# Queries and attention output ordered by token modulo 16, and value products split into 64-weight halves of a PSUM bank

**Profile.** How to read it: one execution, slowest core, us unless ns; L and a number is a source line. 1 busy time by engine, 2 the same in 40 slices (tenths; PEclk the granted TensorE clock), 3 DMA queues, 4 the chain that set the end, 5 groups by cost and what they waited for, 6 DMA issues and landing times.

```text
span 3940.2 us, 80742 instructions; the slowest of 8 cores (3911.1 to 3940.2 us)
## 1 busy us (share of the span) xinstructions
PE 3722.6 (94%) x31168; PEld 2217.0 (56%) x31168; DVE 1715.1 (44%) x2713; ACT 1680.7 (43%) x2573; POOL 184.3 (5%) x216
## 2 busy tenths in 40 slices
PE   5898899999989989999989998999999998999997
PEld 4666645644656664654466665474446666546444
DVE  3355522443545542254345553244343555224435
ACT  3366632521246662432225665252122666415213
POOL 0000000000000000000000000000010000000000
PEclk8999999999999989999999998999999999999999
DMA  5433223223452222322443322222254233232224
GB/s 136 93 74 82 53 33 43 36 29 49 80 111 61 61 63 35 41 33 33 59 105 75 76 61 52 36 38 33 33 66 117 61 75 73 33 43 34 33 33 118
DMA packets 443456, 236.16 MB, mean 60 GB/s; under 512 B 204624, under 2 KB 438480, under 8 KB 443088
## 3 DMA queue, kind: packets, MB, share of 16 engines
q0 software_dynamic: 216448, 109.07, 21.8%
q1 hardware_dynamic: 226640, 121.93, 10.8%
HBM read 306.48 MB, written 33.55 MB: 86 GB/s over the span
## 4 chain that ended last, share of the span: by engine, by line
PE 89%; DMA 7%; DVE 1%; ACT 1%; issue 1%; POOL 0%; SPq 0%; DVEq 0%; ACTq 0%; POOLq 0%
PE ps L170 88%; DMA arena<-vd 5%; DMA arena<-w_in 2%; ACT arena L508 1%; DVE arena L749 1%; PE ps L229 1%; DVE arena L724 0%; DMA arena<-x 0%; PE ps L502 0%; DMA out<-arena 0%; PE ps L402 0%; POOL arena L979 0%; DVE arena L896 0%; DVE arena L773 0%; SPq L984 0%
## 5 line engine op out<-in xcount | busy, mean ns | idle before, releaser
L170 PE MATMUL ps<-arena 128*128 128x512 bf16 (+5 forms) x30880 | 3675.9, 294 | 164.2 <-DMA arena<-vd 70.7
L170 PEld LDWEIGHTS ps<-arena 128*128 128x128 bf16 (+1 forms) x30880 | 2176.6, 111 | 1661.4 <-issue 407.6
L508 ACT ACTIVATE arena<-ps 128x512 bf16<-128x512 f32 (+3 forms) x1760 | 1300.8, 751 | 1987.8 <-PE ps L170 1924.1
L724 DVE TENSOR_TENSOR arena<-ps,arena 128x512 bf16<-128x512 f32 (+3 forms) x800 | 529.4, 673 | 938.4 <-PE ps L170 864.3
L724 DVE TENSOR_TENSOR arena<-arena 128x1024 bf16<-128x1024 bf16 (+2 forms) x1028 | 626.2, 622 | 439.6 <-ACT arena L508 420.7
L798 DVE CAST arena<-ps 128x512 bf16<-128x512 f32 x256 | 177.0, 692 | 523.0 <-PE ps L170 523.0
L508 ACT ACTIVATE arena<-arena 128x512 f32<-128x512 f32 (+4 forms) x528 | 263.5, 533 | 151.9 <-DVE arena L724 126.6
L979 POOL DMA_DIRECT2D arena<-w_in x144 | 126.2, 879 | 2482.6 <-PE ps L170 2378.1
L896 DVE SCALAR_TENSOR_TENSOR arena<-arena,ps 128x512 bf16<-128x512 bf16 x128 | 87.9, 687 | 67.3 <-ACT arena L508 67.3
L749 DVE SCALAR_TENSOR_TENSOR arena<-arena 128x512 bf16<-128x512 f32 (+1 forms) x160 | 107.6, 745 | 14.3 <-ACT arena L508 14.3
L767 DVE CAST arena<-ps 128x512 bf16<-128x512 f32 x64 | 43.8, 689 | 137.7 <-PE ps L170 137.7
(11 more groups left out here) (15 smaller groups left out, 84.0 us busy)
## 6 DMA issues: line engine op xcount, KB each, us to landing
arena<-w_in POOLq DMA_DIRECT2D x144, 512.0 KB, 7.3
arena<-vd SPq DMA_DIRECT2D x96, 768.0 KB, 9.8
vd<-arena SPq DMA_DIRECT2D x128, 192.0 KB, 2.0
arena<-w_o POOLq DMA_DIRECT2D x32, 512.0 KB, 5.7
arena<-x SPq DMA_DIRECT2D x16, 512.0 KB, 13.7
arena<-w_pb POOLq DMA_DIRECT2D x16, 512.0 KB, 5.6
arena<-w_pa POOLq DMA_DIRECT2D x16, 512.0 KB, 6.2
out<-arena SPq DMA_DIRECT2D x16, 512.0 KB, 6.4
```

The lines of the kernel that those rows point to most:

```text
L170: return eng.matmul(out, lhsT=lhsT, rhs=rhs, start=start, stop=stop, skip_group_check=True)
L508: return eng.activation(out=out, in_=in_, func=func, scale=scale)
L724: return eng.tensor_tensor(out=out, in0=a, in1=b, op=op)
```

**Timings so far.**

| what | value |
|---|---|
| time, median of 3 runs | 3945.34 us (3935.06 to 3956.91) |
| the profiled execution: its own time / span of its slowest core | 3941.72 us / 3940.2 us |
| TensorE matmuls busy | 3722.6 us, 94% of the span, 31168 instructions |
| VectorE / ScalarE busy | 1715.1 us (44%) / 1680.7 us (43%) |
| share of the chain that ended last: TensorE / DMA | 89% / 7% |
| loads of values (vd), 96 of them | 768 KB each, median 9.8 us from issue to landing |
| mean granted TensorE clock, cores 0 to 7 | 0.967 to 0.973 |

**Reference program.**

```python
DILATED_PATTERNS = ((128, 1), (512, 4), (2048, 16))   # window, dilation
for (w, d) in DILATED_PATTERNS:      # each query sees keys t - j*d, j = 0..w//d
    s = q . k * 64**-0.5 - slope * distance
    p = exp(s - m);  l = sum(p);  o = (p @ v) / l
# the three are combined by their denominators:
o = sum(l * exp(m - m_all) * o) / sum(l * exp(m - m_all))
y_b = o * silu(b_gate)
merged = g_a * (y_a @ w_proj_a) + g_b * (y_b @ w_proj_b)
x = x + merged @ w_out
```

**Change tried.** Queries are written in blocks of 512 with tokens ordered by their number modulo 16, and the attention output keeps that order until VectorE takes the projection of branch B out of PSUM, where it goes back to the order of tokens. The second pattern then touches runs of 32 columns, the third one run of 32, and the first runs of 8. Each value product is replaced by four: the two heads' outputs go to the two halves of one bank, and the two heads' denominators (64 columns of ones) to the two halves of bank 7. One logarithm and one multiplication over 128 partitions take the place of two over 64. In the last of a pair's four blocks the third pattern comes first and the first pattern last, and the load of VL2 is issued before that of VL1.

```diff
 def task(n, i):
-    kind = "s3" if i == 2 else "s12"
-    a = ((4, 6, 0, 0, 2) if b == 3 else (0, 2, 0, 4, 6))[i]
+    kind = "s3" if i == (0 if b == 3 else 2) else "s12"
+    a = ((0, 4, 6, 0, 2) if b == 3 else (0, 2, 0, 4, 6))[i]
+def queries_of(block, pat, u):
+    if pat == 0:
+        return block.rearrange("p (r j m) -> p j r m", r=16, j=4)[:, u, :, :]
+    if pat == 1:
+        return block.rearrange("p (k r m) -> p r k m", k=4, r=4)[:, u, :, :]
+    return block[:, u * 32:(u + 1) * 32]
...
-                    ins = mm(ps[bank + hh][:, cols], kt[r, k], qt[r, q], True, True)
+                    q = queries_of(qt[r, 512 * b:512 * (b + 1)], pat, u)
+                    out = ps[bank + hh][:, cols]
+                    if pat < 2:
+                        out = out.rearrange("p (a m) -> p a m", a=(16, 4)[pat])
+                    ins = mm(out, kt[r, k], q, True, True)
...
-            for hh in range(2):
-                pt, key, ob = m.PT[t % 4], ("o", l, n, hh), 5 + (2 * n + hh) % 3
...
-                    vst = vbuf[:, tile, 0:128] if hh == 0 else vbuf[:, tile, 64:192]
-                    return mm(ps[ob][:, ocols], vst, pt[:, hh, pcols], first, False)
+            ob = 5 + n % 2
...
+                for what, bank in (("o", ob), ("d", 7)):
+                    for hh in range(2):
+                        r = slice(hh * 64, hh * 64 + 64)
+                        w = vbuf[:, tile, hh * 128:hh * 128 + 64] if what == "o" else vbuf[:, tile, 64:128]
+                        p = pt[:, hh, pcols]
+                        if pat < 2:
+                            p = p.rearrange("p (a m) -> p a m", a=(16, 4)[pat])
+                        ins = mm(queries_of(ps[bank][r, :], pat, u), w, p, first, False)
...
-            act(m.DD[0:64, :], ps[oa][64:128, :], AF.Ln)
-            act(m.DD[64:128, :], ps[ob][0:64, :], AF.Ln).then_inc(sem["lnd"], 1)
+            act(m.DD, ps[7], AF.Ln).then_inc(sem["evac"][7], 1)
...
-                act(m.T1[k % 4], ps[bank][:, :], AF.Silu).then_inc(sem["evac"][bank], 1)
+                act(m.T1[k % 4].rearrange("p (r m) -> p r m", r=16), ps[bank].rearrange("p (m r) -> p r m", r=16),
+                    AF.Silu).then_inc(sem["evac"][bank], 1)
...
+                eng.tensor_copy(out=m.QT[hp % 2][:, s * 512:(s + 1) * 512].rearrange("p (r m) -> p r m", r=16),
+                                in_=ps[bank].rearrange("p (m r) -> p r m", r=16)).then_inc(sem["evac"][bank], 1)
...
-            for hh in range(2):
-                r = slice(hh * 64, hh * 64 + 64)
-                bank = result(("o", l, n, hh))
-                tt(m.VY[r, hp, b * 512:(b + 1) * 512], ps[bank][r, :], m.DD[r, :],
-                   ALU.mult).then_inc(sem["evac"][bank], 1)
+            bank = result(("o", l, n))
+            tt(m.VY[:, hp, b * 512:(b + 1) * 512], ps[bank], m.DD, ALU.mult).then_inc(sem["evac"][bank], 1)
...
-                tt(m.M[:, n, s * 512:(s + 1) * 512], ps[bank][:, :], t1, ALU.mult).then_inc(sem["evac"][bank], 1)
+                tt(m.M[:, n, s * 512:(s + 1) * 512].rearrange("p (m r) -> p m r", r=16),
+                   ps[bank].rearrange("p (r m) -> p m r", r=16), t1.rearrange("p (m r) -> p m r", r=16),
+                   ALU.mult).then_inc(sem["evac"][bank], 1)
...
             load_v0(hp)
+            load_v2(hp)
             load_v1(hp)
-            load_v2(hp)
```

More of the change, by code:

```diff
@@ L43, in __init__ @@
         self.GN = self.new([NL * 8], F32)
-        self.GF = self.new([8], F32)
+        self.GF = self.at(self.top - 256, [8], F32)
         self.WSM = self.new([8, 128], BF16)
@@ L48, in __init__ @@
         self.TRI = self.new([128], F32)
-        self.DIST = self.new([256], F32)
+        self.DIST = self.new([640], F32)
         self.ONES = self.new([128], BF16)
@@ L57, in __init__ @@
         self.DD = self.at(t + 8192, [512], F32)
-        self.MK = [self.at(t + 11264 + i * 2560, [2, 2, 256], BF16) for i in range(2)]
-        self.MK3 = [self.at(t + 11264 + i * 2560 + 2048, [2, 128], BF16) for i in range(2)]
+        self.MK = [self.at(t + 10240 + i * 2560, [2, 2, 256], BF16) for i in range(2)]
+        self.MK3 = [self.at(t + 10240 + i * 2560 + 2048, [2, 128], BF16) for i in range(2)]
         self.T1 = [self.at(t + i * 1024, [512], BF16) for i in range(4)]
@@ L105, in pieces @@
         q = slice(j * 128, (j + 1) * 128)
-        out.append((0, q, slice((j - 1) * 128, j * 128) if j else None, q, j - 1, j, slice(jq * 128, jq * 128 + 128)))
+        out.append((0, jq, slice((j - 1) * 128, j * 128) if j else None, q, j - 1, j))
     for r in range(4):
         q = slice(512 * b + r, 512 * (b + 1), 4)
-        out.append((1, q, slice(512 * (b - 1) + r, 512 * b, 4) if b else None, q, 4 * r + b - 1, 4 * r + b,
-                    slice(r, 512, 4)))
-    return out
+        out.append((1, r, slice(512 * (b - 1) + r, 512 * b, 4) if b else None, q, 4 * r + b - 1, 4 * r + b))
+    return out
+def queries_of(block, pat, u):
[4 more added lines that the diff above has]
+    return block[:, u * 32:(u + 1) * 32]
 def weight_chunks(d):
@@ L273, in scores, with both @@
             qt, kt = m.QT[hp % 2], m.KT[hp % 2]
-            def both(cols, k, q):
+            def both(cols, k, pat, u):
                 for hh in range(2):
                     r = slice(hh * 64, hh * 64 + 64)
-                    ins = mm(ps[bank + hh][:, cols], kt[r, k], qt[r, q], True, True)
+                    q = queries_of(qt[r, 512 * b:512 * (b + 1)], pat, u)
[3 more added lines that the diff above has]
+                    ins = mm(out, kt[r, k], q, True, True)
                 return ins
@@ L282, in scores @@
                 for u in range(2):
-                    pat, q, kprev, kcur, _, _, _ = pieces(b)[a + u]
+                    pat, nq, kprev, kcur, _, _ = pieces(b)[a + u]
                     if kprev is not None:
-                        both(slice(u * 256, u * 256 + 128), kprev, q)
-                    ins = both(slice(u * 256 + 128, u * 256 + 256), kcur, q)
+                        both(slice(u * 256, u * 256 + 128), kprev, pat, nq)
+                    ins = both(slice(u * 256 + 128, u * 256 + 256), kcur, pat, nq)
             else:
                 for r in range(16):
-                    ins = both(slice(r * 32, (r + 1) * 32), slice(r, S, 16), slice(512 * b + r, 512 * (b + 1), 16))
+                    ins = both(slice(r * 32, (r + 1) * 32), slice(r, S, 16), 2, r)
             end(("s", l, t), ins)
@@ new lines, in values, with pv @@
+            pt = m.PT[t % 4]
+            okey, dkey = ("o", l, n), ("d", l, n)
+            ob = 5 + n % 2
+            if okey not in opened:
+                begin(okey, ob)
+                begin(dkey, 7)
+            def pv(vbuf, tile, pcols, pat, u):
+                first = okey not in opened
+                opened.add(okey)
+                for what, bank in (("o", ob), ("d", 7)):
[6 more added lines that the diff above has]
+                        ins = mm(queries_of(ps[bank][r, :], pat, u), w, p, first, False)
+                return ins
@@ new lines, in values @@
+            if kind == "s12":
+                for u in range(2):
+                    pat, nq, kprev, kcur, tprev, tcur = pieces(b)[a + u]
+                    vbuf = m.VL1 if pat else m.VL0[hp % 2]
+                    if kprev is not None:
+                        pv(vbuf, tprev, slice(u * 256, u * 256 + 128), pat, nq)
+                    ins = pv(vbuf, tcur, slice(u * 256 + 128, u * 256 + 256), pat, nq)
+            else:
+                for r in range(16):
+                    ins = pv(m.VL2, r, slice(r * 32, (r + 1) * 32), 2, r)
@@ L331, in values @@
+            end(("pv", l, t), ins)
+            v.done[okey] = v.groups
             v.done["oall", l, hp] = v.groups
@@ L575, in mask_pair @@
             for hh, pat in ((0, 0), (0, 1), (1, 0), (1, 1), (0, 2), (1, 2))[2 * i:2 * i + 2]:
[L576 to L579, removed]
+                out = m.MK[hp % 2][:, hh, pat, :] if pat < 2 else m.MK3[hp % 2][:, hh, :]
+                ins = act(out, m.DIST[:, pat * 256:min(pat * 256 + 256, 640)], AF.Exp, -SLOPES[2 * hp + hh] * (1, 4, 16)[pat])
             ins.then_inc(sem["mk"], 1)
@@ L597, in weights_of @@
             if t >= 4:
-                eng.wait_ge(sem["pe"], v.done["pv", l, t - 4, 1])
+                eng.wait_ge(sem["pe"], v.done["pv", l, t - 4])
             act(m.PT[t % 4].rearrange("p a c -> p (a c)"), ps2[bank // 2], AF.Exp, 0.125).then_inc(sem["evac"][bank], 1)
@@ L603, in normalise @@
                 return
-            oa = result(("o", l, n, 0))
-            ob = result(("o", l, n, 1))
+            result(("o", l, n))
             if n:
-                k = ("o", l, n - 1, 1)
+                k = ("o", l, n - 1)
                 eng.wait_ge(sem["evac"][v.bank[k]], v.evac[k])
-            act(m.DD[0:64, :], ps[oa][64:128, :], AF.Ln)
-            act(m.DD[64:128, :], ps[ob][0:64, :], AF.Ln).then_inc(sem["lnd"], 1)
-            eng.wait_ge(sem["lnd"], l * 32 + n + 1)
```

(26 more changed lines are left out.)

**Effect.** The edit saved 2.7% of the run time.

The changed kernel takes 3841.28 us in the median of four runs; against the kernel before its ratio is 0.9734, with a 95% interval from 0.9691 to 0.9778, so it is 2.2 to 3.1% faster. The profiled execution took 3839.91 us, with a span of 3838.4 us on its slowest core, 101.8 us less than before.

The account below looks back on a forecast made before the run. The prediction took TensorE's matmul stream and waits to bound the attention loop. Some 40 us from scores and 45 us from waits, with nothing from value products, made about 85 us less: 3865 us, between 3730 and 4080.

Parts of the forecast that it names:

- What bounds the loop: Attention loop: TensorE bounds it, so its matmul stream and waits count; ScalarE and VectorE lose work off the path.
- Runs instead of strides in the products: Second pattern's value products: runs of 32 columns replace the stride of four, priced at 69 ns instead of 119 ns.
- Pairs on the two halves overlap: Value products: if the two of a pair overlap, 32 pairs of 128 columns take 69 ns, 2.2 us a step.
- the warning against it: Score products, already pairs on two halves of the rows, take 68 ns each, which looks little like overlap.
- no overlap: Value products: if pairs do not overlap, 6.0 us a step, 230 us more in all, about 4090 us.
- The products: Value products per step: 4.2 us before, 4.1 us after, with 64 short ones at perhaps 30 ns; no loss.
- The scores: Score products of the second pattern: reading queries in runs may give 0.3 us a step, some 40 us.
- The waits: TensorE's 70.7 us of waits for values: an earlier load in the last block gives 45 us back.
- The total: Whole kernel: about 85 us less, 3865 us, between 3730 and 4080; faster 0.50, slower 0.39.

**Why the kernel became faster, and where the prediction was right.**

The main cause is the order of columns. With it and the new order of tasks, but value products left whole at 128 weights, the kernel took 0.9624 of the time before (3787 to 3791 us); the whole change took 0.9734 (3841 us), and products in halves with the old order of columns took 1.0032. With the new order, products of 128 columns left whole took 280.5 us instead of 370.8 us, and scores of 128 columns 202.4 us instead of 255.8 us. The old order of tasks and loads, put back alone, cost 0 to 14 us. So the new order of columns takes some 3.8% off, of which the order of tasks can be a small part, and the halves give some 1.1% of it back.

- **What bounds the loop: right.** The forecast said that only the stream of matmuls and its waits count. TensorE's busy time fell by 109.7 us and the span of the slowest core by 101.8 us, while VectorE and ScalarE lost 104.5 and 81.9 us of work that was not on the path.
- **Runs instead of strides in the products: right.** The second pattern's products were priced like the first's, 69 ns for a whole product of 128 columns instead of 119 ns. Measured: 16 whole products or 32 halves take 1.1 us a step with runs of 32 columns, and 1.9 us with every fourth column, whole or halved alike.
- **Pairs on the two halves overlap: right, and the warning against it rested on a misread row.** With the order of the products changed, so that neighbours write the same half, the same 15744 products took 636.9 us instead of 448.1 us and the kernel 3970.7 us; no overlap had been priced at 230 us, and this run lost 129 us. The warning was that scores, in pairs on two halves of the rows, took 68 ns each. That is busy time divided by count, and scores run in groups of eight, in which the last one's duration of some 0.2 us counts in full. Eight scores of the kernel before, in a step at the full clock, with queries on every fourth column (306.6 to 308.2 us) and with queries in a row (314.0 to 316.4 us):

```profile
L170 PE MATMUL ps<-arena 64*128 64x128 bf16 x8 | 0.7, 294 | 0.0
L170 PE MATMUL ps<-arena 64*128 64x128 bf16 x8 | 0.4, 219 | 0.0
```

  Without the last one's duration the eight in a row start within 0.2 us, which is less than 30 ns from one to the next. By the start times in the trace, the two of a pair start 3 to 4 ns apart and the next pair 52 to 64 ns later, so pairs overlapped in the kernel before too; every fourth column about doubled the time of a pair.
- **The products: mis-sized, in the short halves.** The forecast read 4.2 us a step before and 4.1 us after, with the short half products at 30 ns each, a guess that no row showed, and called this no loss. Measured, the products of 128 and of 32 columns together, spread over the 128 steps, took (370.8 + 154.7) / 128 = 4.1 us before and (286.4 + 161.7) / 128 = 3.5 us after: the short halves took 20 ns each, so 64 of them 1.3 us instead of 1.9 us, because their pairs overlap as well. That is some 77 us for the run, where the forecast's sum had nothing.
- **The scores: mis-sized, on the low side.** Some 40 us was expected from reading queries in runs; 54.8 us came for 128 columns and 9.8 us for 32.
- **The waits: wrong.** 45 us was to come back from earlier loads of values. The wait for values fell by 23.1 us (70.7 to 47.6), but 10.8 us for the copy of queries and 22.4 us put down to issue (nothing shown that it waited for) appeared, and TensorE's idle time in all rose from 217.6 to 225.5 us. With the old order of tasks put back, the wait for values was 78.9 us and the time 3841.6 and 3854.8 us, 0 to 14 us more. A shorter wait in one place met other waits.
- **The total: near, and in part by luck.** The forecast of 3865 us stood 24 us above the measured 3841 us. Its 85 us were 40 for scores and 45 for waits. Measured, the products gave 77 us and the scores 65 us; as the groups overlap less than before, this is 110 us of TensorE's busy time, and the waits took 8 us of it, which leaves the 102 us of the span. So 45 us that did not come were made good by products from which nothing was expected.

What the forecast did not see is that the halves were a loss. It weighed them against the old products; against whole products in the new order, the short ones lose 38 us (161.7 instead of 123.8 us), because a whole one is down from 38 ns to 30 ns as well when it no longer writes every sixteenth column. The products of 128 columns lose some 6 us more; the rest of the 51 us or so between the two kernels was not taken apart. The saved work of ScalarE and VectorE cannot pay for that, as TensorE sets the pace.

**What to carry to other kernels.**

Where TensorE is the limit, look at the pattern of the matmul's output and moving operand before its count: two groups of one shape that differ only by a stride can be compared in the trace step by step. Put an order that suits the matmuls into copies that other engines make anyway. Test the parts of a change apart, for a good part can hide a bad one, and price a split product against the whole one in the same order of columns.

**What the runs showed of the hardware.**

- A matmul of 128 columns and 128 weights took 119 ns when its PSUM output was every fourth column, and 69 ns in runs of 8 or 32 columns (busy time of 16 divided by 16). From one start to the next, by the start times in the traces at the full clock, it was 109 ns and 56 ns. Of 32 columns it took 38 ns on every sixteenth column and 30 ns in a row, as means of the whole run; from start to start 29 and 25 ns at the full clock, and 53 and 27 ns at the lower one.
- Scores of 128 columns went from 68 to 53 ns (busy time divided by count, whole run) with queries read in runs; there the output and the weights kept their pattern. Eight of them took 0.7 us on every fourth query and 0.4 us in a row or in runs.
- A copy on VectorE that turns the order of tokens (reading PSUM at every sixteenth column) took no longer than the plain one. In the changed kernel the copy of keys, which stays plain, is the first line, and that of queries the second:

```profile
L822 DVE CAST arena<-ps 128x512 bf16<-128x512 f32 x128 | 88.6, 692 | 156.5 <-PE ps L178 156.5
L819 DVE CAST arena<-ps 128x512 bf16<-128x512 f32 x128 | 88.6, 692 | 362.3 <-PE ps L178 362.3
```

- Two half products of 128 columns on the two halves of a bank took 69 ns together, as long as one whole product, but two of 32 columns 39 ns against 30 ns of a whole one. By start times the two of a pair start 3 to 4 ns apart, and pairs follow each other at 56 ns for 128 columns and 32 ns for 32; neighbours on the same half start 56 and 31 to 32 ns apart, so there each half costs what a pair does. The Trainium skill says in "TensorEngine Tiling (Array Packing)", section Tiling Modes, that tiles operate independently, so that different tiles can load weights and multiply in parallel. The traces agree for the two halves of the columns: with neighbours on the same half the short products took 34 ns each instead of 20 ns.
- TensorE's idle time put to issue was 22.4 us in the changed kernel, in 25 pieces of up to 1.9 us; 24.5 us with the old order of tasks, 8.8 us with halves in the old order of columns, 3.5 us with the products in a slower order. With whole products there was none before the change, and 16.0 us in the new order, in 94 pieces of up to 0.3 us; but that core's trace lacks 410 matmuls, and the six cores with all records show 0 to 0.5 us. So it came with the 7,872 more matmuls. All 19 pieces over 0.3 us of the changed kernel ended 1.3 to 1.8 us after a packet on the queue that the page calls instruction (q8) had ended, which holds for about one random moment in twenty. The pages have more packets on that queue, first before, then after:

```profile
q8 instruction: 261, 4.28, 0.4%
q8 instruction: 323, 5.29, 0.6%
```

  This points to TensorE waiting for its instructions; no run varied that.
